# TensorE's loops over heads and column groups written out, and the pooling band as one 144-column matrix

## What was changed

The three inner loops of TensorE's program become Python loops, so that their bodies stand in the program three, two and two times; the loop over the layers stays, and so do the loops of all other engines. In `band`, the matmul of prompt tile t now has 144 output columns: its own 128 and the first 16 of the tile after it, so that the second matmul of a tile falls away (the last tile keeps 128 columns). The first matmul of a bank starts the accumulation, the last one ends it. The constant matrices are laid out for that.

```diff
--- before.py
+++ after.py
@@ -77,8 +77,11 @@
 STAGES = NT * (HEADS + 2 * G_OUT)
 
 
-C_MASKP, C_MASKS, C_BAND0, C_BAND, C_PREV, C_BANDS, C_HISTS = (i * P for i in range(7))
-C_D = 7 * P
+TAIL = 16
+REACH = P + TAIL
+C_MASKP, C_MASKS, C_BANDS, C_HISTS = (i * P for i in range(4))
+C_BAND0, C_BAND = 4 * P, 4 * P + REACH
+C_D = 4 * P + 2 * REACH
 C_D2 = C_D + NT
 C_VP = C_D2 + NT
 C_GP, C_GS = C_VP + 1, C_VP + 2
@@ -1189,11 +1192,10 @@
                             t, ch = (j, c) if c < 2 else (NPT, j)
                             out = bank[:, j * P:(j + 1) * P]
                             cols = slice(ch * P, (ch + 1) * P)
-                            if t == 0:
-                                last = mm(out, Z[:, 0, cols], head[:, C_BAND0:C_BAND0 + P])
-                            elif t < NPT:
-                                mm(out, Z[:, t, cols], head[:, C_BAND:C_BAND + P], stop=False)
-                                last = mm(out, Z[:, t - 1, cols], head[:, C_PREV:C_PREV + P], start=False)
+                            if t < NPT:
+                                first, n = C_BAND if t else C_BAND0, REACH if t < NPT - 1 else P
+                                last = nc.tensor.matmul(bank[:, t * P:t * P + n], Z[:, t, cols], head[:, first:first + n],
+                                                        start=(t == 0), stop=(t == NPT - 1), skip_group_check=True)
                             else:
                                 r = SB * HIST
                                 mm(out, Z[:, t, cols], head[:, C_BANDS:C_BANDS + P], stop=False)
@@ -1332,7 +1334,7 @@
 
                     stream(pe.snap(q0 + 2), jobs=gate_jobs)
 
-                with pe.Fori(0, HEADS - 1) as h:
+                for h in range(HEADS - 1):
                     kv_and_gates(h)
                     stream(pe.snap(l * G_LAYER + h * G_HEAD + G_HEAD))
 
@@ -1364,7 +1366,7 @@
                         last.then_inc(side_ready, 1)
 
                 stream(q0, K_OUT, out_jobs, t0=s_out0)
-                with pe.Fori(1, G_OUT - 1) as g:
+                for g in range(1, G_OUT - 1):
                     stream(pe.snap(q0 + g), K_OUT)
                 s0 = pe.snap(l * S_LAYER + S_PG0)
 
@@ -1461,9 +1463,10 @@
         w = WINDOWS[h]
         inside = (n[:, None] <= n[None, :]) & (n[:, None] > n[None, :] - w)
         eye = np.eye(P)
+        late = (n[:, None] - P > n[None, 0:TAIL] - w) / w
         t[:, C_BAND0:C_BAND0 + P] = inside / np.minimum(w, n + 1.0)[None, :] - eye
         t[:, C_BAND:C_BAND + P] = inside / w - eye
-        t[:, C_PREV:C_PREV + P] = (n[:, None] - P > n[None, :] - w) / w
+        t[:, C_BAND0 + P:C_BAND0 + REACH] = t[:, C_BAND + P:C_BAND + REACH] = late
         t[:, C_BANDS:C_BANDS + P] = (same & inside) / w - eye
         r = np.arange(SB * HIST)
         t[0:SB * HIST, C_HISTS:C_HISTS + P] = ((r // HIST)[:, None] == b[None, :]) & \
```

## The computation

```python
hn = rmsnorm(h, g_mix)
z = hn @ w_in                                  # 2048 x 6144
u, gp, q, k, v, gr = jnp.split(z, 6, axis=-1)
# pooling: four groups of 256 channels, windows w = 2, 4, 8, 16
# pooled[t] = (sum of u over the last w tokens) / min(w, pos + 1) - u[t]
y_pool = (pooled per group @ w_pool) * pool_scale * silu(gp)
o, S_new = retention(rotary(q), rotary(k), v, S0)   # four heads of 256
o = groupnorm(o) * g_gn * silu(gr)
h = h + concat(y_pool, o) @ w_out              # 2048 x 2048
gate = sigmoid(rmsnorm(h, g_ple) @ w_pg)       # 2048 x 2048
h = h + gate * (p_i @ w_ple)                   # 256 x 2048
```

## The kernel as it stood

| | before |
|---|---|
| median of 3 runs | 2565.87 us (2562.92 to 2566.51) |
| profiled execution | 2563.76 us, span 2562.2 us |
| TensorE busy | 2518.1 us, 98% of the span |
| VectorE, ScalarE, GpSimd busy | 36%, 27%, 9% |
| granted TensorE clock, mean | 0.997 of full |

### Profiler output for the unedited kernel

The page is one execution under the profiler, slowest core; times in us unless marked ns, Lnnn a source line. Parts: engine busy times, 40 slices in busy tenths (PEclk is TensorE's granted clock), DMA queues, the critical chain, the costliest instruction groups (busy, mean ns, idle before and its releaser), DMA issues.

```text
span 2562.2 us, 33463 instructions
## 1 busy us (share of the span) xinstructions
PE 2518.1 (98%) x11857; PEld 2070.6 (81%) x11857; DVE 925.8 (36%) x1483; ACT 679.5 (27%) x1058; POOL 219.0 (9%) x301
## 2 busy tenths in 40 slices
PE   8999999999999999999999999999999999999997
PEld 6887887888887888888888878878888878888885
DVE  3333333333335322433433432433433452234334
ACT  4221121121123212512452121121122132225224
POOL 1101001001001000000010110010010010000003
PEclk9999999999999999999999999999999999999998
DMA  7334234234233223122332432432332432322213
GB/s 248 101 107 133 62 110 133 64 106 134 71 108 122 95 99 107 58 86 78 128 104 81 116 125 68 116 125 68 115 124 68 116 113 99 105 92 80 94 66 115
DMA packets 177678, 265.28 MB, mean 104 GB/s; under 512 B 15768, under 2 KB 122032, under 8 KB 177536
## 3 DMA queue, kind: packets, MB, share of 16 engines
q1 hardware_dynamic: 143968, 174.89, 21.3%
q0 software_dynamic: 23280, 75.71, 8.9%
q10 hardware_dynamic: 10288, 12.70, 2.1%
HBM read 221.24 MB, written 42.00 MB: 103 GB/s over the span
## 4 chain that ended last, share of the span: by engine, by line
PE 97%; DVE 1%; issue 1%; ACT 1%; DMA 0%; ACTq 0%; POOL 0%; POOLq 0%; DVEq 0%
PE acc L1125 29%; PE acc L1127 28%; PE acc L1126 28%; PE side L1161 9%; PE side L1157 2%; PE side L1216 1%; PE osb L1276 1%; DVE H L897 0%; DMA stage<-in_g_ple 0%; ACT stage L505 0%; DVE Ss L880 0%; DVE H L958 0%; PE osb L1161 0%; ACT H L703 0%; ACT Z L500 0%
## 5 line engine op out<-in xcount | busy, mean ns | idle before, releaser
L1125 PE MATMUL acc<-Whi,Ahi 128*128 128x512 f32 x3200 | 1276.2, 399 | 9.7 <-issue 6.5
L1127 PE MATMUL acc<-Whi,Alo 128*128 128x512 f32 x3200 | 1248.3, 390 | 0.0
L1126 PE MATMUL acc<-Wlo,Ahi 128*128 128x512 f32 x3200 | 1247.3, 390 | 0.0
L450 ACT ACTIVATE Whi<-raw 128x1024 fp32r<-128x1024 f32 x321 | 340.2, 1060 | 1472.4 <-PE acc L1127 1469.9
L1125 PEld LDWEIGHTS acc<-Whi,Ahi 128*128 128x128 f32 x3200 | 601.4, 188 | 146.6 <-issue 13.5
L1127 PEld LDWEIGHTS acc<-Whi,Alo 128*128 128x128 f32 x3200 | 601.1, 188 | 128.3
L1126 PEld LDWEIGHTS acc<-Wlo,Ahi 128*128 128x128 f32 x3200 | 602.0, 188 | 117.3
L731 DVE TENSOR_TENSOR Wlo<-raw,Whi 128x1024 fp32r<-128x1024 f32 x321 | 396.1, 1234 | 718.4 <-ACT Whi L450 716.2
L741 DVE SCALAR_TENSOR_TENSOR Alo<-side,parl,Ahi 128x512 fp32r<-128x512 f32 (+1 forms) x198 | 98.3, 544 | 138.6 <-ACT Ahi L458 108.5
L356 POOL DMA_DIRECT2D out_new_ret_sample<-Ss x64 | 47.0, 736 | 801.4 <-DVE Ss L880 798.8
L1012 DVE COPY Z<-side 128x512 f32<-128x512 f32 (+1 forms) x48 | 28.9, 603 | 229.9 <-PE side L1161 229.9
(11 more groups left out here) (108 smaller groups left out, 1131.1 us busy)
## 6 DMA issues: line engine op xcount, KB each, us to landing
raw<-in_w_in SPq DMA_DIRECT2D x386, 256.0 KB, 2.8
raw<-in_w_out SPq DMA_DIRECT2D x128, 256.0 KB, 3.3
raw<-in_w_pg SPq DMA_DIRECT2D x128, 256.0 KB, 3.2
Ss<-in_state_ret POOLq DMA_DIRECT2D x64, 256.0 KB, 5.8
out_new_ret_sample<-Ss POOLq DMA_DIRECT2D x64, 256.0 KB, 2.8
h_residual<-H POOLq DMA_DIRECT2D x8, 1280.0 KB, 13.2
Z<-h_residual POOLq DMA_DIRECT2D x8, 1280.0 KB, 8.1
X<-kv_parts ACTq DMA_DIRECT2D x16, 384.0 KB, 5.4
```

The lines of the kernel that those rows point to most:

```text
L450: nc.scalar.activation(Whi[:, p % 2], raw[:, p % 2], ACT.Copy).then_inc(w_hi, 1)
L1125: nc.tensor.matmul(acc[:, t], Ahi[:, k, tok], Whi[:, p % 2, kk], start=(s == 0), stop=False)
L1126: nc.tensor.matmul(acc[:, t], Ahi[:, k, tok], Wlo[:, p % 2, kk], start=False, stop=False)
L1127: mm = nc.tensor.matmul(acc[:, t], Alo[:, k, tok], Whi[:, p % 2, kk], start=False, stop=(s == KT - 1))
```

## Measured

New time over old: 0.9918, so faster.

| | before | after |
|---|---|---|
| median | 2565.78 us (2562.92 to 2566.51, 4 runs) | 2544.38 us (2543.68 to 2544.52, 4 runs) |
| profiled span | 2562.2 us | 2542.7 us |
| ratio | | 0.9918, 95% interval 0.9903 to 0.9934 |

What follows compares the result with a forecast made beforehand. The prediction took TensorE to bound the kernel everywhere; 9.4 us from the bands and 6.0 us from the loop over heads made 15.4 us off 2565.9, giving 2550.5 us, range 2546 to 2556.

Steps and rivals of the forecast that it cites:

- its sign: Whole kernel: faster by over 0.2% at chance 0.94, within 0.2% at 0.04, slower at 0.02.
- That TensorE bounds the kernel: Whole run: TensorE busy 2518.1 of 2562.2 us, so shortening its program shortens the run while the weights keep coming.
- The bands, 9.4 us: Band matmuls on the chain: each of 16 units goes from 1.56 to 0.97 us, saving 9.4 us together.
- The loop over heads, 6.0 us: TensorE's listed stalls after four jumps back, 1.73, 1.23, 1.73 and 1.32 us: straight code saves 6.0 us.
- The loops over column groups bring little: Jumps of TensorE's loops over column groups: none among the chain's longest pieces, so writing them out should save little.
- That the stalls are instructions not there yet after the jump: TensorE's stalls of 1.23 to 1.73 us after jumps over heads: nothing is waited for, so instructions are missing.
- The feared case: Each of 26 streams formerly in loops stalls 1.73 us on late-fetched code: 45 us lost against 15.4 saved, 2595 us.

## Review

### Why the prediction was wrong in its size and right in its sign

The kernel went from 2565.78 to 2544.38 us, 21.4 us faster; 15.4 us had been forecast (2550.5 us, range 2546 to 2556). The main cause of the measured outcome is in two nearly equal parts: the 144-column bands alone, with all loops kept, took 10.35 us off, and the loops written out alone, with the old bands, took 10.30 off, as TensorE no longer waits for its instructions behind the jump back over a head.

- **That TensorE bounds the kernel, so that whatever shortens its program shortens the run: right.** It is busy for 98% of the span before and 99% after, and the final chain is 97% TensorE in both.
- **The bands, 9.4 us: right.** A unit of seven float32 matmuls took 1.56 us on the chain, one of four takes 0.96 (0.97 was forecast). Pricing by the unit's stretch of the chain held; the 274 ns that the trace gives for one such matmul record overlap with those of its neighbours.
- **The loop over heads, 6.0 us: the term that was mis-sized.** The four jumps back cost 10.7 us, 2.86 and 2.49 us in the first layer and 2.92 and 2.40 in the second, by the time from a head's first band unit to the next one's, less the 1.2 us of the bands. The prediction summed only the pieces that the chain calls issue and that are long enough to be listed (1.73, 1.23, 1.73 and 1.32 us), and took what else there is for a little more or less. Two parts were missing. Ahead of each listed stall, by two token tiles, TensorE had already stood idle once (0.50, 0.67, 0.54 and 0.43 us, 2.1 in all), which the trace put down to ScalarE draining an accumulator. That attribution was false: at the first jump the matmul needed only the first of five drains, which was done some 2.5 us before it started, and with TensorE's loops alone written out and ScalarE's loop kept the wait was gone. And idle time is less than what a gap costs: by the starts of the matmuls, which follow each other every 0.23 us in an unbroken row, each of the eight gaps costs about 0.26 us more than its idle time, another 2.1 us. The sum, 6.0 + 2.1 + 2.1 = 10.2 us, is close to the 10.30 that the run measured.
- **The loops over column groups bring little: right.** With these two as loops again and the rest as after, the kernel took 2543.13 us, 21.4 less than the kernel before in the same session: all of the gain was still there.
- **That the stalls are instructions not there yet after the jump: borne out.** Around each jump back over a head the trace has three instruction fetches, and none in the answering stretches after the change. With only one jump a layer left, the kernel took 2547.73 us, 4.6 over the one with the short loops back in the same session. And a short loop, free before, cost 17.0 us for two jumps once its pass was made 944 matmul records long with matmuls whose results are not used (2673.02 us as a loop, 2655.99 written out). So it is the length of the code that is jumped over, not what stands at that place. At what length it begins to cost was not tried: a pass of 240 matmul records is free, one of 902 is not.
- **What is left of the 21.4 us: open.** The two parts measured alone make 20.65 us; the missing 0.75 is within the intervals of the runs.
- **The feared case, that straight code is fetched late in every stream (2595 us): did not come.** After the change the straight code's fetches (98 packets over the run) leave no stall in the chain at the former jumps.

The Trainium skill, "Runtime: NRT & Kernel Launch", section "Instruction fetch mechanics", says that fetching runs ahead only in a straight line, and that a taken branch whose target is outside the pages held has to fetch it before going on. With that rule this case's traces agree: three fetches around each jump over a head, none in the answering stretches after the change, and the stall behind the jump.

### What to carry to other kernels

Price a loop on the bounding engine by the distance between like marks of two passes, one with a jump between and one without, before any piece of the chain: it holds all that the jump costs, whatever the chain calls it. In the trace before, it was 193.64 and 193.30 us from one head to the next with a jump between and 190.77 without: 2.87 and 2.53 us a jump could be read there ahead of any run. Write out a loop whose pass is long; one whose pass is short can stay, as its second pass needed fewer fetches and the jump cost nothing that was seen. Where the chain puts a wait to another engine right behind a jump, look whether the thing waited for was done long before.

### What the runs showed of the hardware

- The jump back of one loop over column groups cost nothing with a pass of 240 matmul records and 8.5 us with one of 944. About a third of the 8.5 was not the stall itself but the clock: after 3.10 us without work behind a row of small matmuls the granted clock was 0.50 (1.2 GHz) for the next step, and 1.00 (2.4 GHz) again by 946 us, as the step after it began. At the first jump over a head, with an idle time of 0.50 and of 1.73 us in TensorE's record, the matmuls behind were back at one start every 0.23 us from the second on, and the clock stayed at 1.00.
- TensorE's idle time at the one jump that all kernels keep, that over the layers, was not steady: 0.49 us before, 0.75 after, 0.35 with the bands alone and 1.14 with the loops alone. What makes it long is open; it differs by as much as the two parts fall short of the whole (10.35 + 10.30 against 21.4). An issue piece of the chain need not be TensorE's: with the bands alone the chain has one of 2.22 us there, between two pieces of ScalarE, while TensorE's matmuls went on.
- Instruction fetches come in blocks: 100 packets for 1.64 MB before, 16.4 kB each. The Trainium skill, "Runtime: NRT & Kernel Launch", section "Instruction fetch mechanics", gives blocks of 16 KiB, and the trace agrees.
